# A hybrid attention and retention layer on eight cores: when weights and constants are loaded, where the first scores stand, and a re-priced order of the engines

## The chip, the cores and the metric

The kernel runs as one program on all 8 cores of one Trainium2 chip. Each core has five engines that run their own instruction streams and meet at semaphores: TensorE (PE, matrix products into the banks of PSUM, called ps0 to ps7), VectorE (DVE), ScalarE (ACT), GpSimd (POOL), and SyncE (SP), which here issues every DMA. The metric is the device time of the slowest core in microseconds (us), lower is better; the median over runs counts.

## The reference

Batch 4, 8192 tokens, width 1024, one layer. Half of the mixed width comes from attention, half from retention:

```python
h = rmsnorm(x, norm_g[l])
proj = jnp.einsum('bsd,de->bse', h, w_in[l])
aq, ak, av, az, rq, rk, rv, rz = jnp.split(proj, cuts, axis=-1)
#   512, 128, 128, 512, 256, 256, 512, 512 columns
a = sliding_window_attention(aq, ak, av, att_sinks[l]) * jax.nn.silu(az)
r = retention(rq, rk, rv, ret_gn_g[l]) * jax.nn.silu(rz)
mix = jnp.concatenate([a, r], axis=-1)
x = x + jnp.einsum('bse,ed->bsd', mix, w_out[l])
...
return rmsnorm(x, final_g)
```

Attention has 8 query heads of 64 over 2 key heads, a causal window of 128 keys, and a learned sink beside the scores in the softmax. Retention has 4 heads (64 wide for q and k, 128 for v) in chunks of 128 tokens: scores inside a chunk with a decay, a state carried from chunk to chunk (`state * chunk_decay + kv`), and a norm per head behind it.

## The kernel before

**Who does what.** A core takes one half (4096 tokens) of one sequence, as 32 main chunks of 128 tokens (`NM`). Retention's state at the start of that half comes from the 4096 tokens in front: those are the core's 32 prefix chunks (`NP`). A core with the first half of a sequence gets zeros for them, so that all eight do the same work. In the text the chunks of a core are numbered 0 to 31 (prefix) and 32 to 63 (main).

**A prefix chunk.** `load` brings x (128x1024 float32, into one of 7 slots xs). `front` squares and sums it on ScalarE (L681), takes the power -1/2 on GpSimd, and scales x into bf16 on ScalarE or VectorE (L527, L529). `T` transposes on TensorE (L702) and copies to hT (L513 on ScalarE, L515 on VectorE). `P` is the key projection of retention alone, 8 matmuls of 256 columns (L709), followed by the rotation of pairs (L751, L754, L520) with tables that GpSimd makes from cs_pre and dk_pre (`st_gen`, from the tiles gate and dkt). `G` adds the chunk's keys times its normalised x to a sum in four PSUM banks (L950), and behind the last prefix chunk `GT` and `GF` turn this sum into the state by transposes and one product with the value weights.

**A main chunk.** `P` projects attention's queries (L715, weights Wb, and rk's part of Wa), keys, values, and retention's q, k, v (L715, L709, weights Wa); `P2` the two gates (L709, weights Wb) with a tanh in ScalarE (L845, L848). `SC` makes the scores of attention against this chunk and the one before (four matmuls of 512 columns, L875), their exponentials on ScalarE (L878), and the causal selection on GpSimd (L884). `R` transposes retention's q and k by a DMA (L859), `scT` makes its scores (L894), `PV` multiplies the probabilities by the values (L908), `OR` makes retention's output and `KV` updates the state (L936). `M` transposes the mixture by a DMA, `O` is the output projection (L1030) with the residual and the last norm (L1039 and below), `store` writes. From chunk 34 on hT comes by DMA transposes (L692) instead of TensorE.

**Weights and constants.** All weights arrive in float32 in three staging tiles (wstage0 to wstage2) and are cast to bf16 by ScalarE (L596, L593 for the output weights) or, for the output weights, by GpSimd too; the value weights by VectorE (L617 to L622). A staging tile is free again when its cast is done. `load_wk` brings retention's key weights in two loads at the very start. `load_wr` brings each of 8 row blocks of the rest in two loads of 1280 columns; the second half of a row block holds one part of the attention queries and all of the gates. Load i is issued at step `-4 + (30*i)//15` or, if less, `-4 + i*(NP-2)//15`. `load_wo` brings the output weights in 8 loads, steps NP-6 to NP+1. The constants of the main part (gn_col, sinks, cdtab, masks, causal, fg_rep: 1.05 MB) are loaded by `emit_late_consts` at step NP-12, together with their first use: VectorE's work on the sinks and gains (L570 to L578), ScalarE's scaling of fg_rep (L580).

**What sets the order.** The stages are emitted step by step. In step t the list `order` (L31) is gone through, and each stage runs for chunk t minus its offset:

```python
order=[("T", None, -1), ("load", -9, -3), ("tload", -3, -4), ("R", None, 0), ("M", None, 2), ("store", None, 4), ("GF", 2, None),
       ("PV", None, 1), ("OR", None, 1), ("KV", None, 1), ("O", None, 3), ("G", 1, None), ("SC", None, 0),
       ("T", -2, None), ("P", -1, -1), ("scT", None, 0), ("P2", -1, -1),
       ("GT", 1, None), ("front", -4, -3)],
```

Behind that stands a planner, `Sched.schedule`. It plays the whole program with an estimated cost for every instruction (`estimate_costs`, L162 to L212) and picks the next instruction that can start earliest; TensorE and SyncE keep their order of emission (window 1), the other three may take any of the next 64. Where an instruction may run on two engines (copies, casts, the scaling of x), the one where it would end first gets it. So a change of a cost changes both the order in an engine's queue and who does a copy. On the chip each engine then runs its queue strictly in that order, and an instruction that waits holds up all behind it; SyncE's DMA issues are such a queue too. Dependencies are kept per buffer (`Buf`); before, a matmul on weights waits for all eight row blocks of the tile.

## Time and profile before

| | before |
|---|---|
| time, median of 3 runs | 655.32 us (654.82 to 656.1) |
| profiled execution: span of the slowest core | 651.8 us (the eight: 645.2 to 651.8) |
| time of a run outside the span | 3.5 us |
| TensorE busy | 589.0 us, 90% |
| VectorE busy | 506.3 us, 78% |
| ScalarE busy | 382.9 us, 59% |
| GpSimd busy | 202.5 us, 31% |
| DMA | 102.25 MB, 157 GB/s on the mean |
| from 20 to 80 us: TensorE, VectorE, DMA | 48.25, 55.22 of 60 us; 0.99, 329 GB/s |
| from 185 to 600 us: TensorE | 413.58 of 415 us |

The span is that of one profiled execution on its slowest core; the timed median lies 3.5 us above it. The share of the whole span mixes three parts: the start and the prefix (to about 117 us, where the first main projections start), four main chunks in which the pipeline fills and the prefix's sum is turned into the state (to about 185 us), and then the steady part, in which a chunk takes about 15.6 us (168.05 to 185.24 is the last longer one). Rows of the timeline give the start, the duration, the engine, the operation with output and input tile, and behind a bar the idle time in front of it and what ended it.

### The profile page before, as it was taken

Reading aid. Unit: us, or ns where it says so; the run is one execution under the profiler, and the core shown is the slowest. Engines: PE = TensorE matmul, PEld = TensorE weight load, DVE = VectorE, ACT = ScalarE, POOL = GpSimd, SP = SyncE. Lnnn points to the kernel's source line nnn. Section 1 sums busy time; section 2 is a strip of 40 time slices with the busy share of each in tenths; the row PEclk is TensorE's granted clock in tenths of the full one; section 3 lists DMA queues with packets and bytes.
Section 4 is the critical chain, followed back from the end, with each engine's and each line's share of the span. In section 5 each row is a group of like instructions: output and inputs, shape, how many; then the busy total and the mean of one; then the engine's idle time right before and its main releaser. Section 6 shows DMA issues by size and latency. Waiting matters only on the chain.

```text
span 651.8 us, 18763 instructions; the slowest of 8 cores (645.2 to 651.8 us)
## 1 busy us (share of the span) xinstructions
PE 589.0 (90%) x4999; PEld 357.0 (55%) x4999; DVE 506.3 (78%) x1000; ACT 382.9 (59%) x650; POOL 202.5 (31%) x261
## 2 busy tenths in 40 slices
PE   0597839988899999999999999999999999999983
PEld 0465526645556655555666655555555556665531
DVE  1799948646688888788887888888988788887774
ACT  4688857774456655555556565665665655564431
POOL 2755423122223223222233232232322232222231
PEclk9999969999899999999999999999999999999988
DMA  8999997842446655646445556575454455434232
GB/s 188 339 312 340 325 317 250 267 112 66 98 104 132 135 137 138 171 116 147 130 131 130 132 130 136 125 154 162 121 149 133 131 132 130 122 81 99 60 97 98
DMA packets 122216, 102.25 MB, mean 157 GB/s; under 512 B 101376, under 2 KB 101760, under 8 KB 122112
## 3 DMA queue, kind: packets, MB, share of 16 engines
q1 hardware_dynamic: 122112, 101.06, 57.2%
q8 instruction: 42, 0.69, 0.4%
q14 instruction: 62, 0.51, 0.3%
HBM read 59.88 MB, written 16.78 MB: 118 GB/s over the span
## 4 chain that ended last, share of the span: by engine, by line
PE 77%; DMA 6%; DVE 5%; issue 4%; ACT 3%; POOL 3%; SPq 1%; DVEq 0%; POOLq 0%; ACTq 0%
PE ps L709 35%; PE ps L1030 16%; PE ps L715 10%; PE ps L875 4%; PE ps L908 2%; DMA wstage<-w_o 2%; DMA fg_rep_s<-fg_rep 2%; DMA dkt<-dk_pre 2%; PE ps L950 2%; SPq L500 1%; PE ps L996 1%; PE ps L894 1%; PE ps L936 1%; PE ps L992 1%; POOL tb L663 1%
## 5 line engine op out<-in xcount | busy, mean ns | idle before, releaser
L709 PE MATMUL ps<-Wa,hT 128*128 128x512 bf16 (+2 forms) x1032 | 165.5, 314 | 4.2 <-DVE hT L515 2.6
L709 PEld LDWEIGHTS ps<-Wa,hT 128*128 128x128 bf16 x1032 | 87.8, 99 | 60.9 <-issue 4.9
L1030 PE MATMUL ps<-Wo,mixT 128*128 128x512 bf16 x512 | 118.7, 386 | 1.4 <-DVE mixT L515 1.4
L709 PE MATMUL ps<-Wb,hT 128*128 128x512 bf16 x512 | 115.7, 379 | 0.6 <-ACT sqk L782 0.6
L884 POOL TENSOR_SCALAR_AFFINE_SELECT PT<-PT 128x1024 bf16<-128x1024 bf16 x63 | 76.7, 1224 | 49.7 <-ACT PT L878 49.6
L1030 PEld LDWEIGHTS ps<-Wo,mixT 128*128 128x128 bf16 x512 | 49.5, 99 | 56.6 <-issue 5.4
L1003 POOL TENSOR_TENSOR gns<-gns,neghalf 128x4 f32<-128x4 f32 x32 | 33.6, 1049 | 145.6 <-DVE gns L1001 119.4
L709 PEld LDWEIGHTS ps<-Wb,hT 128*128 128x128 bf16 x512 | 48.6, 98 | 54.3 <-issue 1.4
L878 ACT ACTIVATE PT<-ps,negC 128x1024 bf16<-128x1024 f32 x64 | 70.7, 1111 | 12.7 <-PE ps L715 11.6
L681 ACT ACTIVATE junk<-xs 128x1025 bf16<-128x1025 f32 x64 | 67.7, 1057 | 9.7 <-DMA xs<-x_all 7.9
L1039 ACT ACTIVATE junk<-yy 128x1025 bf16<-128x1025 f32 x32 | 34.0, 1063 | 59.9 <-DVE yy L1034 25.3
L684 POOL TENSOR_TENSOR stat<-stat,neghalf 128x1 f32<-128x1 f32 x64 | 41.7, 659 | 75.0 <-ACT junk L681 66.0
L715 PEld LDWEIGHTS ps<-hT,Wb 128*128 128x128 bf16 x1024 | 60.8, 99 | 7.2 <-issue 1.1
L715 PE MATMUL ps<-hT,Wb 128*128 128x128 bf16 x1024 | 63.7, 221 | 0.0
L845 ACT ACTIVATE gate<-ps 128x512 f32<-128x512 f32 x64 | 38.2, 597 | 39.2 <-PE ps L709 18.4
L1041 POOL TENSOR_TENSOR stat<-stat,neghalf 128x1 f32<-128x1 f32 x32 | 17.8, 557 | 136.7 <-ACT junk L1039 81.7
L1034 DVE TENSOR_TENSOR yy<-ps,xs 128x512 f32<-128x512 f32 x64 | 44.0, 687 | 8.7 <-PE ps L1030 6.0
L513 ACT ACTIVATE Sbfp<-Sst 128x256 bf16<-128x256 f32 x30 | 12.5, 417 | 64.5 <-DVE Sst L941 64.5
L848 DVE SCALAR_TENSOR_TENSOR gate<-gate,ps 128x512 f32<-128x512 f32 x64 | 43.6, 681 | 6.3 <-ACT gate L845 5.5
L1050 DVE SCALAR_TENSOR_TENSOR yy<-yy,stat,fg_rep_s 128x1024 f32<-128x1024 f32 x31 | 41.2, 1329 | 4.7 <-POOL stat L1041 3.9
L875 PE MATMUL ps<-aqT,kTa 128*128 128x512 bf16 x128 | 34.3, 379 | 6.8 <-DVE mix L923 3.6
L751 DVE TENSOR_TENSOR rotu<-ps,tb 128x512 f32<-128x512 f32 x48 | 33.0, 687 | 8.3 <-PE ps L709 7.5
(127 smaller groups left out, 931.1 us busy)
## 6 DMA issues: line engine op xcount, KB each, us to landing
xs<-x_all SPq DMA_DIRECT2D x64, 512.0 KB, 8.2
out<-yy SPq DMA_DIRECT2D x31, 512.0 KB, 3.3
wstage<-w_r SPq DMA_DIRECT2D x16, 640.0 KB, 13.7
tb<-tabs SPq DMA_DIRECT2D x32, 256.0 KB, 4.4
wstage<-w_o SPq DMA_DIRECT2D x8, 512.0 KB, 6.8
wstage<-w_k SPq DMA_DIRECT2D x2, 512.0 KB, 5.9
gate<-cs_pre SPq DMA_DIRECT2D x2, 512.0 KB, 13.1
fg_rep_s<-fg_rep SPq DMA_DIRECT2D x1, 512.0 KB, 13.1
```

Source lines behind the costliest of these rows:

```text
L681: S.add("act", lambda e: e.activation(out=junk[:, 0:D + 1], in_=xs[sx][:, 0:D + 1], func=AF.Square, accum_out=stat[st][:, 0:1]), reads=[b_ ...
L684: S.add("pool", lambda e: e.tensor_tensor(out=stat[st][:, 2:3], in0=stat[st][:, 0:1], in1=neghalf[:, 0:1], op=ALU.pow), reads=[b_stat[st], ...
L709: S.add("pe", lambda e, kb=kb: e.matmul(bank[:, c0:c0 + n], lhsT=hT[c % 2][:, kb * 128:(kb + 1) * 128], rhs=W[:, kb, w0:w0 + n], start=(kb ...
L715: S.add("pe", lambda e, kb=kb: e.matmul(bank[:, c0:c0 + 128], lhsT=W[:, kb, w0:w0 + 128], rhs=hT[c % 2][:, kb * 128:(kb + 1) * 128], start ...
L845: S.add("act", lambda e, bank=bank, gi=gi: e.activation(out=gate[s2][:, gi * 512:(gi + 1) * 512], in_=bank[:, 0:512], func=AF.Tanh, scale= ...
L848: S.add("dve", lambda e, bank=bank, gi=gi: e.scalar_tensor_tensor(out=gate[s2][:, gi * 512:(gi + 1) * 512], in0=gate[s2][:, gi * 512:(gi + ...
L875: S.add("pe", lambda e, bank=bank, sk=sk, g=g, first=first: e.matmul(bank[:, g * 512:(g + 1) * 512], lhsT=kTa[sk][g][:], rhs=aqT[s2][:], s ...
L878: S.add("act", lambda e, blk=blk, bank=bank: e.activation(out=PT[s2][blk][:], in_=bank, func=AF.Exp, bias=negC[s2][:, 0:1], scale=ATT_SCAL ...
L884: S.add("pool", lambda e, blk=blk, sgn=sgn, op=op: e.affine_select(out=PT[s2][blk][:], in_=PT[s2][blk][:], pattern=[[0, 8], [-sgn, 128]], ...
L1030: S.add("pe", lambda e, kb=kb, bank=bank, half=half: e.matmul(bank[:, 0:512], lhsT=mixT[s2][:, kb * 128:(kb + 1) * 128], rhs=Wo[:, kb, hal ...
L1034: S.add("dve", lambda e, bank=bank, half=half: e.tensor_tensor(out=yy[s2][:, half * 512:(half + 1) * 512], in0=bank[:, 0:512], in1=xs[sx][ ...
L1050: S.add("dve", lambda e: e.scalar_tensor_tensor(out=yy[s2][:, 0:D], in0=yy[s2][:, 0:D], scalar=st[:, 2:3], in1=fg_rep[:], op0=ALU.mult, op ...
```

## The change

The edit has six parts.

1. **Gates' weights.** The 16 loads of w_r shrink from 1280 to 768 columns (values, keys and values of attention in the even ones; retention's queries and attention's queries in the odd ones) and go out at steps `-4 + (26*i)//15`. The gates' columns come in 8 loads of 1024 columns of their own at steps NP-9 to NP-2.
2. **Output weights.** Four loads at step NP, four at NP+1, instead of one a step from NP-6 on.
3. **Constants.** They are loaded at step NP-6, and their first use stands at step NP-1. fg_rep has a load of its own (NP+1) with its own semaphore, and is scaled at NP+2.
4. **Start.** The two loads of key weights are issued two steps later, behind two loads of x, and dkt goes ahead of the cs table, one step later than before.
5. **First scores.** In steps NP+1 and NP+2 (chunks 33 and 34) `SC` stands behind `P` and `scT`, just ahead of `P2`, instead of ahead of `P`.
6. **Planner and waits.** The costs are written anew (matmuls `n/2400 + 0.0024` us, ScalarE `0.068 + n*0.000833`, VectorE `0.07 + n*0.00104`, a tail behind each until the result is visible, DMA by bytes at 335 GB/s), fixed costs at single places go, and a matmul on weights waits only for its own row block and its own group of columns.

```diff
-WP = 1280
+WR = 2560
+WP = 1024
...
                     if e == "pe":
                         n = free_size(kw["rhs"]) if r.name == "matmul" else free_size(a[1])
-                        c = max(0.058, n / 2160.0) + (0.024 if n == 256 else 0.0)
+                        c = max(0.029, n / 2400.0 + 0.0024)
+                        tail = 0.17
                     elif e == "sp":
-                        c = 0.45
...
+                        c = 1.26 if r.name == "dma_start_transpose" else 0.45
...
                         if e == "act":
-                            c = 0.2 + n * 0.00083 + (0.09 if kw.get("scale") is not None else 0.0)
+                            c = 0.068 + n * 0.000833
                             if kw.get("accum_out") is not None:
-                                c += 0.2
+                                c, tail = 1.25, 0.0
...
                         elif e == "dve":
-                            c = 0.15 + n * 0.00104
+                            c = 0.07 + n * 0.00104
...
+                        elif r.name == "affine_select":
+                            c = 1.06
...
-    def schedule(self, window=40, lat=0.2, dma_lat=4.5, urgency=True, bin_us=0.5, bias=None, bias_pre=None):
+    def schedule(self, window=40, lat=0.07, rate=335e3, urgency=True, bin_us=0.5, bias=None, bias_pre=None):
...
-    b_Wa = b_Wa_k + b_Wa_rest
+    b_Wa_k, b_Wa_rest, b_Wak_v, b_Wrq, b_Wb, b_Wz, b_Wo = (
+        [Buf(f"{n}{k}") for k in range(8)] for n in ("Wak", "War", "Wkv", "Wrq", "Wb", "Wz", "Wo"))
...
-    consts_late = [(gn_col[:, 0:4], gn_d), (sinks, snk_d), (cdtab, cd_d), (masks, msk_d), (causal, cz_d), (fg_rep, fg_d)]
+    consts_late = [(gn_col[:, 0:4], gn_d), (sinks, snk_d), (cdtab, cd_d), (masks, msk_d), (causal, cz_d)]
...
-    def emit_late_consts():
+    def load_late_consts():
         for t, d_ in consts_late:
...
+    def emit_late_consts():
         S.add("dve", lambda e: e.tensor_scalar(out=sinks2[:], ...
...
+    def load_fg():
+        S.add("sp", dma(fg_rep[:, :], fg_d[:, :]), writes=[b_fgs], dmaq="fg")
+
+    def emit_fg():
         S.add("act", lambda e: e.activation(out=fg_rep[:], in_=fg_rep[:], func=AF.Copy, scale=math.sqrt(D)),
-              reads=[b_constB], writes=[b_fgs])
+              reads=[b_fgs], writes=[b_fgs])
...
-        S.add("sp", dma(st_t[:, :], wr_d[kb * 128:(kb + 1) * 128, part * WP:(part + 1) * WP]), writes=[b_st], dmaq=q)
+        lo, hi = ((0, 768), (768, 1536), (1536, 2560))[part]
+        S.add("sp", dma(st_t[:, 0:hi - lo], wr_d[kb * 128:(kb + 1) * 128, lo:hi]), writes=[b_st], dmaq=q)
         col = g_col[:, kb:kb + 1]
+        if part == 2:
+            cast(Wb[:, kb, B_AZ:WB], st_t[:, 0:1024], col, b_st, b_Wz[kb])
+            return
         if part == 1:
-            cast(Wb[:, kb, 256:WB], st_t[:, :], col, b_st, b_Wb[kb])
+            cast(Wa[:, kb, A_RQ:A_RK], st_t[:, 0:256], col, b_st, b_Wrq[kb])
+            cast(Wb[:, kb, B_AQ:B_AZ], st_t[:, 256:768], col, b_st, b_Wb[kb])
             return
...
-        cast(Wa[:, kb, 512:1024], st_t[:, 512:1024], col, b_st, b_Wa_rest[kb])
-        cast(Wb[:, kb, 0:256], st_t[:, 1024:1280], col, b_st, b_Wb[kb])
+        cast(Wa[:, kb, 512:768], st_t[:, 512:768], col, b_st, b_Wak_v[kb])
...
     for i in range(16):
-        w_tasks.setdefault(min(-4 + (30 * i) // 15, -4 + (i * (NP - 2)) // 15), []).append(
-            lambda i=i: load_wr(i // 2, i % 2))
+        w_tasks.setdefault(-4 + (i * 26) // 15, []).append(lambda i=i: load_wr(i // 2, i % 2))
     for i in range(8):
-        w_tasks.setdefault(NP - 6 + i, []).append(lambda i=i: load_wo(i))
+        w_tasks.setdefault(NP - 9 + i, []).append(lambda i=i: load_wr(i, 2))
+        w_tasks.setdefault(NP + i // 4, []).append(lambda i=i: load_wo(i))
...
-                  reads=[b_hT[c % 2]] + b_W, writes=[bb])
+                  reads=[b_hT[c % 2]] + b_W[kb::8], writes=[bb])
...
-            mm_tok(bank, bb, 0, Wb, b_Wb, w0, 512, c)
+            mm_tok(bank, bb, 0, Wb, b_Wz, w0, 512, c)
...
-                    reads=[b_mixT[s2]] + b_Wo, writes=[bb])
+                    reads=[b_mixT[s2], b_Wo[kb]], writes=[bb])
...
+    sc_late = [x for x in order if x[0] != "SC"]
+    at = [x[0] for x in sc_late].index("P2")
+    sc_late[at:at] = [x for x in order if x[0] == "SC"]
     for t in range(t_first, NT + 5):
-        if t == t_first:
+        if t == t_first + 2:
             load_wk(0)
             load_wk(1)
-        if t == t_first + 2:
+        if t == t_first + 3:
+            S.add("sp", dma(dkt[:, :], dk_d[:, :]), writes=[b_dkt], dmaq="dkt")
             load_cs(0)
-            S.add("sp", dma(dkt[:, :], dk_d[:, :]), writes=[b_dkt], dmaq="dkt")
         if t == 2 and NP > 16:
             load_cs(1)
-        if t == max(0, NP - 12):
+        if t == NP - 6:
+            load_late_consts()
+        if t == NP - 1:
             emit_late_consts()
+        if t == NP + 1:
+            load_fg()
+        if t == NP + 2:
+            emit_fg()
...
-        for name, off_pre, off in order:
+        for name, off_pre, off in (sc_late if NP < t <= NP + 2 else order):
```

SyncE's queue before, around the constants (step 20 of the prefix's 32); xs is a block of x (chunk c lies in slot c modulo 7), wstage a staging tile, and behind the arrow stands what is loaded:

```order
L500 DMA xs0<-x_all 128x1024
L500 DMA gn_col_s<-gn_col 128x4
L500 DMA sinks_s<-sinks_rep 128x8
L500 DMA cdtab_s<-cdtab 128x256
L500 DMA masks_s<-masks 128x512
L500 DMA causal_s<-causal01 128x512
L500 DMA fg_rep_s<-fg_rep 128x1024
L500 DMA wstage2<-w_r 128x1280
L500 DMA xs1<-x_all 128x1024
L500 DMA xs2<-x_all 128x1024
L500 DMA wstage0<-w_r 128x1280
```

The same queue after, around the constants, which now stand where the main part begins (xs3 is chunk 31, the last of the prefix):

```order
L510 DMA xs3<-x_all 128x1024
L510 DMA wstage0<-w_r 128x1024
L510 DMA xs4<-x_all 128x1024
L510 DMA wstage1<-w_r 128x1024
L510 DMA xs5<-x_all 128x1024
L510 DMA wstage2<-w_r 128x1024
L510 DMA gn_col_s<-gn_col 128x4
L510 DMA sinks_s<-sinks_rep 128x8
L510 DMA cdtab_s<-cdtab 128x256
L510 DMA masks_s<-masks 128x512
L510 DMA causal_s<-causal01 128x512
L510 DMA wstage0<-w_r 128x1024
```

The constants, now without fg_rep, have moved from behind chunk 28's x to behind chunk 33's and stand between the gates' loads, which are the ones of 1024 columns; all loads of w_o come later still.

TensorE's queue before, at the scores of chunk 33 (L875), behind the state update of chunk 32:

```order
L936 MATMUL ps<-rv2,qkp 128x128 x4
L875 MATMUL ps<-aqT1,kTa0_0 128x512
L875 MATMUL ps<-aqT1,kTa0_1 128x512
L875 MATMUL ps<-aqT1,kTa1_0 128x512
L875 MATMUL ps<-aqT1,kTa1_1 128x512
L715 MATMUL ps<-hT0,Wb 128x128 x32
L715 MATMUL ps<-hT0,Wa 128x128 x8
L709 MATMUL ps<-Wa,hT0 128x128 x8
L709 MATMUL ps<-Wa,hT0 128x512 x16
L769 MATMUL ps<-sqq0,ones_bf 128x512
L894 MATMUL ps<-qkT1 128x128 x4
L709 MATMUL ps<-Wb,hT0 128x512 x16
```

The same place after:

```order
L956 MATMUL ps<-rv2,qkp 128x128 x4
L735 MATMUL ps<-hT0,Wb 128x128 x32
L735 MATMUL ps<-hT0,Wa 128x128 x8
L729 MATMUL ps<-Wa,hT0 128x128 x8
L729 MATMUL ps<-Wa,hT0 128x512 x16
L789 MATMUL ps<-sqq0,ones_bf 128x512
L914 MATMUL ps<-qkT1 128x128 x4
L895 MATMUL ps<-aqT1,kTa0_0 128x512
L895 MATMUL ps<-aqT1,kTa0_1 128x512
L895 MATMUL ps<-aqT1,kTa1_0 128x512
L895 MATMUL ps<-aqT1,kTa1_1 128x512
L729 MATMUL ps<-Wb,hT0 128x512 x16
```

The four matmuls of the scores stand behind the projections of the next chunk, its norm sums (L789) and retention's scores (L914), and just ahead of the gates' projection; everything else keeps its place. Chunk 34 has the same move; from chunk 35 on TensorE's order is that of before.

ScalarE's queue before, where the evictions of chunk 32 (kTa, sqk, aqT, sqq, Vaug) start:

```order
L593 ACTIVATE Wo<-wstage2 128x1024
L527 ACTIVATE hh1<-xs5,stat1 128x1024
L593 ACTIVATE Wo<-wstage0 128x1024
L513 ACTIVATE kTa3_0<-ps 64x128
L782 ACTIVATE sqk0<-ps 128x128
L596 ACTIVATE Wo<-wstage1,gn_col_s 128x1024
L513 ACTIVATE aqT0<-ps 128x512
L823 ACTIVATE sqq0<-ps 128x512
L513 ACTIVATE kTa0_1<-ps 64x128
L513 ACTIVATE Vaug0<-ps 128x2x64
```

The same place after:

```order
L612 ACTIVATE Wb<-wstage0,g_col_s 128x1024
L612 ACTIVATE Wb<-wstage1,g_col_s 128x1024
L523 ACTIVATE kTa3_1<-ps 64x128
L612 ACTIVATE Wb<-wstage2,g_col_s 128x1024
L802 ACTIVATE sqk0<-ps 128x128
L523 ACTIVATE aqT0<-ps 128x512
L612 ACTIVATE Wb<-wstage0,g_col_s 128x1024
L843 ACTIVATE sqq0<-ps 128x512
L523 ACTIVATE Vaug0<-ps 128x2x64
L612 ACTIVATE Wb<-wstage1,g_col_s 128x1024
```

Before, casts of the output weights stand ahead of these evictions; now casts of the gates' weights (Wb) stand ahead of them and between them.

## Rows read from the trace of the kernel before

**Rows 1.** The page, part 2: DMA busy tenths in 40 slices of the span.
```profile
DMA  8999997842446655646445556575454455434232
```

**Rows 2.** Stretches: us, busy us (instructions) by engine, PEclk, DMA share, GB/s.
```profile
20.00:80.00 60.00, 48.25 (x420) 33.24 (x418) 55.22 (x91) 48.91 (x73) 33.84 (x53) 1.00 0.99 329
...
85.00:90.00 5.00, 0.00 (x0) 0.00 (x0) 0.00 (x0) 0.44 (x2) 0.00 (x0) 0.65 0.99 329
...
105.00:110.00 5.00, 4.45 (x40) 3.04 (x38) 5.00 (x8) 4.44 (x7) 1.67 (x2) 1.00 0.39 100
...
165.00:175.00 10.00, 7.97 (x65) 5.88 (x66) 5.17 (x14) 4.55 (x9) 2.84 (x3) 0.83 0.52 129
...
185.00:600.00 415.00, 413.58 (x3564) 247.22 (x3563) 349.05 (x710) 244.56 (x433) 124.23 (x134) 1.00 0.53 132
```

**Rows 3.** Groups by form, 20 to 80 us: busy us, mean ns, idle before.
```profile
L709 PE MATMUL ps<-Wa,hT 128*128 128x256 bf16 x176 | 23.7, 279 | 4.1 <-DVE hT L515 2.6 <-ACT hT L513 1.5
```

**Rows 4.** Timeline, 0 to 30 us: start, duration, operation, idle before.
```profile
9.93 1.71 ACT L596 ACTIVATE Wa<-wstage,g_col_s 128x256 bf16<-128x256 f32 x4 [0.42 <-DMA wstage<-w_k]
...
13.27 1.06 ACT L681 ACTIVATE junk<-xs 128x1025 bf16<-128x1025 f32 x1 [0.59 <-DMA xs<-x_all]
...
16.41 0.61 POOL L663 TENSOR_TENSOR tb<-gate,dkt 128x256 f32<-128x256 f32 x1 [2.89 <-DMA dkt<-dk_pre]
...
19.62 1.91 PE L709 MATMUL ps<-Wa,hT 128*128 128x256 bf16 x8
```

**Rows 5.** Timeline, 78 to 96 us.
```profile
80.47 1.04 PE L709 MATMUL ps<-Wa,hT 128*128 128x256 bf16 x8
...
90.39 1.06 ACT L580 ACTIVATE fg_rep_s<-fg_rep_s 128x1024 f32<-128x1024 f32 x1 [4.95 <-DMA fg_rep_s<-fg_rep]
...
93.60 1.91 PE L709 MATMUL ps<-Wa,hT 128*128 128x256 bf16 x8
```

**Rows 6.** Chain of waits, 60 to 135 us: start, us, what.
```profile
77.17 13.13 DMA fg_rep_s<-fg_rep
```

**Rows 7.** Timeline, 103 to 141 us.
```profile
114.67 1.03 PE L709 MATMUL ps<-Wa,hT 128*128 128x256 bf16 x8
...
124.96 3.61 PE L709 MATMUL ps<-Wb,hT 128*128 128x512 bf16 x16
...
133.80 1.95 PE L715 MATMUL ps<-hT,Wb 128*128 128x128 bf16 x32
...
140.37 0.81 PE L709 MATMUL ps<-Wb,hT 128*128 128x512 bf16 x3
```

**Rows 8.** Tiles xs, then wstage: ns min/median/max, first to last start.
```profile
L529 DVE TENSOR_SCALAR mixT<-xs,stat x6: 737/746/1523, 34.9 to 108.2; 128x1024 bf16<-128x1024 f32 x6
...
L596 ACT ACTIVATE Wb<-wstage,g_col_s x16: 494/929/1365, 23.6 to 107.3; 128x256 bf16<-128x256 f32 x8, 128x1280 bf16<-128x1280 f32 x8
...
L500 SPq DMA_DIRECT2D wstage<-w_o x8: 327/328/437, 99.6 to 128.6; - x8
```

**Rows 9.** Timeline, 150 to 190 us.
```profile
152.14 1.23 PE L875 MATMUL ps<-aqT,kTa 128*128 128x512 bf16 x4 [1.21 <-DVE mix L923]
...
154.07 2.30 ACT L878 ACTIVATE PT<-ps,negC 128x1024 bf16<-128x1024 f32 x2
...
155.30 2.48 POOL L884 TENSOR_SCALAR_AFFINE_SELECT PT<-PT 128x1024 bf16<-128x1024 bf16 x2 [0.44 <-ACT PT L878]
...
167.02 1.19 PE L875 MATMUL ps<-aqT,kTa 128*128 128x512 bf16 x4 [2.42 <-DVE mix L923]
...
168.05 3.26 PE L715 MATMUL ps<-hT,Wb 128*128 128x128 bf16 x32
```

**Rows 10.** Timeline, 178 to 188 us.
```profile
179.76 0.65 PE L908 MATMUL ps<-Vaug,PT 128*128 128x65 bf16 x16
...
182.02 0.69 DVE L923 TENSOR_TENSOR mix<-ps,gate 128x512 bf16<-128x512 f32 x1
...
184.37 1.03 PE L875 MATMUL ps<-aqT,kTa 128*128 128x512 bf16 x4
```

## The prediction of the time after the change

> **What bounds the kernel now.** I read the slices of the span first, then the busy time by stretch, then the chain of waits, and last the timeline where the chain named something. The slices, 16.3 us each, show the DMA engines at 0.9 and more up to the sixth and at 0.4 to 0.6 in most later ones [rows 1]: the load is in the first 100 us. By stretch: from 185 to 600 us TensorE is busy 413.58 of 415 us at full clock; nothing the change does there can gain, it can only lose. From 20 to 80 us, in the prefix, TensorE has 48.25 of 60 us, VectorE 55.22, and the DMA engines run at 0.99 and 329 GB/s [rows 2]. In those 60 us TensorE does 22 key projections (176 matmuls of 256 columns, 8 each), one per prefix chunk: 2.73 us a chunk [rows 3]. Two limits lie close together there: VectorE's own work, 55.22/22 = 2.51 us a chunk, and the bytes.
>
> The chain of waits has one piece that is no work at all: 13.13 us on the landing of fg_rep [rows 6]. In the timeline the projection of chunk 22 starts at 80.47 and that of chunk 23 at 93.60, 13.1 us instead of 2.73, because the constants' first use (ACT's scaling of fg_rep at 90.39, and VectorE's on the sinks) stands in those engines' order in front of the next chunks and waits for a load queued behind all others [rows 5]. TensorE, VectorE and ScalarE rest, yet the DMA engines keep 329 GB/s [rows 2]: so removing the stall pays only if the bytes shrink too. After it, chunks 23 to 31 come at (114.67-93.60)/8 = 2.63 us each [rows 5, 7].
>
> **The change part by part.** I number chunks 0 to 31 (prefix) and 32 to 63 (main); P(c) is the start of c's projection.
>
> Start. Two x blocks now go ahead of the two key-weight loads, and the POOL powers of the first chunks ahead of the table building, which today waits for dkt until 16.41 [rows 4]. The fourth load lands at 13.27 at the latest (ScalarE begins on it then), and that is now the second weight load; four casts take 1.71, so P(0) can start at about 15.2 instead of 19.62. A gain of 4.4; bounds 0 (tables late, 16.41 again) and 6.
>
> Bytes. Up to and with the last x, before: 34 x blocks of 0.524 MB, 15 w_r loads of 0.655, 2.2 of key weights and tables, 1.05 of constants, 30.9 MB. After: 34 x, 16 w_r loads of 0.393, 2 gate loads of 0.524, 2.2 of the rest, 27.4 MB. The 3.5 MB less are 10.7 us at 329 GB/s. The DMA engines fall idle at about 105 us (0.39 and 100 GB/s from 105 to 110) [rows 2], with 31.5 MB in by then. Chunk 31's x is the 25.3rd MB after the change: 105 - 6.2/0.329 = 86 us.
>
> Pace. With the bytes out of the way the prefix runs at VectorE's pace. Its instructions are the same (28 scalings, one copy more). Bounds: 2.51 (no idle at all) and 2.73 (as today). I take 2.63, the measured pace after the stall, where x lay ready. P(31) = 15.2 + 31 x 2.63 = 96.7, against 114.67 [rows 7]: 18.0 us earlier, between 14.8 (2.73) and 21.7 (2.51). The stall's 10.4 us and the start's 4.4 are in this difference. x of chunk 31 at 86 leaves 10 us, as much as the six or so steps from x to projection need.
>
> The constants are now used about one chunk before the main part; their 0.5 MB lie behind x of 33 and three gate loads, so they land at about 95, as VectorE gets to them. At most 2 us of a new stall; I put 0.
>
> One instruction of VectorE differs with its neighbours: scaling x takes 0.746 us in the median and up to 1.523 [rows 8]. The Trainium skill (SBUF — State Buffer, Who interferes with whom) says that VectorE's two-port modes and GpSimd lock each other out of a shared port pair for a whole instruction; that speaks against the change, since the same 34 powers and 32 table pieces of POOL now fall into a shorter prefix. By the rule the worst is 28 x 0.78 = 22 us, all of the gain; by the row, with more than half of them at 0.75, it is little. The same skill (DMA: Bandwidth & Descriptors, Rules for kernel authors) asks for 1 MiB or more per DMA, and w_r loads shrink from 0.66 to 0.39 MB; the trace reaches 329 GB/s with loads of 0.52 and 0.66 queued, so I expect no loss, and cannot exclude it at 0.39.
>
> Gates' weights. Eight loads of 0.524 MB, six of them behind the last x. Behind chunk 31's x come 6.5 MB (8 gate loads, 2 x, constants, 3 tables): 19.9 us, and a cast of about 1.15 us (between 0.494 for 256 columns and 1.365 for 1280 [rows 8]): 107 us. Today the gate projections of chunk 32 start 124.96 - 114.67 = 10.3 us after P(31) [rows 7]; after, at 107.0. A tie; I add 0.5 of wait, bounds 0 and 8 (rival 2). Who is behind it: all of TensorE's order, and in ScalarE's queue the evictions of chunk 32, which now stand between the casts.
>
> Output weights. Eight loads, now on SP between x, tables and transposes of chunks 32 and 33. Queued behind the last one, which waits for the cast of the fifth, is the transpose of chunk 34's hT, needed only some 20 us later. Their use is unchanged. Cover: the projections of chunks 33 and 34; I add 0.5, bounds 0 and 5.
>
> Scores of 33 and 34 behind the projections of the next chunk. Today TensorE waits 1.21 us at the scores of 33 and 2.42 at those of 34 (for VectorE's reading of the banks of PV), and after the second wait the 32 matmuls of the next projection take 3.26 us instead of 1.95: the granted clock is 0.83 from 165 to 175, part of it at the lower level [rows 2, 7, 9]. 1.21 + 2.42 + 1.31 = 4.9 us go, if the projections (133.80 to 140.37, 6.6 us [rows 7]) cover the bank. What is late next is PV itself: after the scores come 0.45 us, two exponentials (2.30), and the second selection (half of 2.48) = 4.0 us [rows 9]; TensorE has scores and gates, about 1.0 + 3.6 less 0.1 of overlap = 4.5, in that time. Half a microsecond of slack, twice, with other evictions in ScalarE's queue: I add 0.6, bounds 0 and 4.9.
>
> New order of engines in the steady part. TensorE's is unchanged; VectorE gives copies to ScalarE. The critical spot is the scores' bank: last PV matmul about 180.4, VectorE's reading of it ends at 182.71, scores at 184.37, 1.66 us of slack [rows 10]. One gate product (0.69) now stands before it: 1.0 left. 0 us, bounds -0.5 and +25 (rival 4).
>
> Sum: -18.0 - 4.9 + 0.5 + 0.5 + 0.6 = -21.3. The profiled span is 651.8, so 630.5; the timed median lies 3.5 us above the span (655.32), so 634.0.
>
> **Rivals.** 1: VectorE runs at its floor and nothing new waits: -21.7 - 4.9 = -26.6, 628.7. For it: the bytes leave 10 us. Against: even at 0.99 DMA VectorE idled 8%.
> 2: the weights are late. Three staging slots, in-order SP and ScalarE: today's eight w_o loads take 99.6 to 128.6, 3.6 us each [rows 8]. At that pace the gates' loads end at 86 + 8 x 3.6 = 115, 8 us after they are wanted: 641.5. Against: at the bytes' pace they need 2.5.
> 3: half of it doesn't do what it says: pace stays 2.73 (+3.1) or the scores' wait only moves to PV (+4.3 at most): 637 to 638.
> 4: slower. The new order puts VectorE's PV reading, or ScalarE's evictions, behind something late in each steady chunk. From the point where VectorE reads the PV bank more than 1.0 us later than I count, TensorE pays; with 0.8 us in each of the 27 chunks from 185 us on the 21.3 are eaten; at 1 us it is 655.3 - 21.3 + 27 = 661. For it: the rewritten prices touch all of them; against: 1.0 us of slack, and ScalarE with 244.56 busy of 415 [rows 2].
>
> **Chances.** Forecast 0.49, rival 1 0.15, rival 2 0.16, rival 3 0.12, rival 4 0.08 (of it 0.02 near no change). Own range of the forecast 630 to 638. For 8 in 10: down to 626 (most of rival 1) and up to 644 (rivals 2 and 3). A difference of 0.2% is about what this kernel's measurement can tell: faster 0.92, same 0.02, slower 0.06.
>
> **What would show it.** P(31) near 97 and no idle stretch with full DMA near 85; first gate projection at 107 without a wait on w_r; scores of 33 and 34 without a wait on VectorE, and no drop of the granted clock behind them; TensorE full in the steady part, as today. I am wrong if P(31) is above 101, if gates wait several us on weights, or if any steady chunk shows idle TensorE.

## The result, and the profile after

The changed kernel takes 648.64 us (median of 4 runs, 648.25 to 649.09) against 655.12 (median of 4 runs, 654.82 to 656.1): a ratio of 0.9901, 95% interval 0.9877 to 0.9926. That is 6.5 us faster, where 21.3 were forecast, and outside the range of 626 to 644. Every time from here on is the median of a kernel's runs without those in which the cores of a die, or of both, ran at a lower granted clock and took some per cent longer.

The profiled execution has a span of 646.7 us on its slowest core, core 0. The rows of before are those of core 3 (651.8 us), so I read core 3 after as well; its span is 646.4. The page of after, parts 1 and 2, core 0:

```profile
PE 592.5 (92%) x4999; PEld 359.0 (56%) x4999; DVE 505.8 (78%) x962; ACT 394.3 (61%) x698; POOL 202.4 (31%) x259
...
DMA  7999988963535555655454565564655555533332
```

Against [rows 1], the DMA engines are at 0.8 in the sixth slice (0.9 before) and at 0.9 and 0.6 in the eighth and ninth (0.8 and 0.4): part of the bytes has moved out of the prefix and behind it. By stretch on core 3 (us, busy us and instructions of PE, PEld, DVE, ACT, POOL, granted clock, DMA share, GB/s):

```profile
20.00:32.00 12.00, 8.40 (x56) 5.78 (x55) 9.04 (x15) 8.36 (x15) 6.34 (x11) 1.00 1.00 337
...
20.00:80.00 60.00, 48.73 (x395) 33.53 (x394) 53.47 (x91) 45.52 (x77) 32.94 (x48) 0.97 0.99 313
...
85.00:90.00 5.00, 4.51 (x41) 2.93 (x40) 4.79 (x9) 3.48 (x7) 1.70 (x3) 1.00 1.03 323
...
158.00:165.00 7.00, 7.00 (x43) 3.14 (x42) 1.74 (x4) 2.31 (x3) 2.04 (x2) 0.68 0.40 76
...
185.00:600.00 415.00, 414.83 (x3564) 247.40 (x3562) 350.14 (x671) 257.49 (x474) 126.94 (x133) 1.00 0.55 131
```

Against [rows 2]: from 85 to 90 us nothing stands still any more, the last stretch is as full as it was, and a new hole shows in the clock, 0.68 from 158 to 165. From 20 to 80 us the DMA share is 0.99 as before, with 313 GB/s instead of 329. The timeline of core 3 places the steps:

```profile
14.87 1.91 PE L729 MATMUL ps<-Wa,hT 128*128 128x256 bf16 x8
...
20.01 1.06 ACT L701 ACTIVATE junk<-xs 128x1025 bf16<-128x1025 f32 x1 [3.26 <-DMA xs<-x_all]
...
82.19 1.04 PE L729 MATMUL ps<-Wa,hT 128*128 128x256 bf16 x8
...
84.37 1.04 PE L729 MATMUL ps<-Wa,hT 128*128 128x256 bf16 x8
...
104.01 1.04 PE L729 MATMUL ps<-Wa,hT 128*128 128x256 bf16 x8
...
111.53 1.15 ACT L612 ACTIVATE Wb<-wstage,g_col_s 128x1024 bf16<-128x1024 f32 x1 [1.79 <-DMA wstage<-w_r]
...
113.30 1.89 PE L729 MATMUL ps<-Wa,hT 128*128 128x512 bf16 x8 [1.59 <-ACT sqq L843]
115.24 3.62 PE L729 MATMUL ps<-Wb,hT 128*128 128x512 bf16 x16
...
143.75 1.95 PE L735 MATMUL ps<-hT,Wb 128*128 128x128 bf16 x32
...
151.90 1.06 ACT L701 ACTIVATE junk<-xs 128x1025 bf16<-128x1025 f32 x1 [3.96 <-DMA xs<-x_all]
152.95 0.58 ACT L523 ACTIVATE aqT<-ps 128x512 bf16<-128x512 f32 x1
...
154.37 0.58 PE L789 MATMUL ps<-sqq,ones_bf 128*128 128x512 bf16 x1 [4.32 <-ACT kTa L523]
156.98 0.68 DVE L917 TENSOR_TENSOR scD<-ps,causal_s 128x512 bf16<-128x512 f32 x1
157.81 1.01 PE L895 MATMUL ps<-aqT,kTa 128*128 128x512 bf16 x2 [1.58 <-DVE scD L917]
158.62 5.56 PE L729 MATMUL ps<-Wb,hT 128*128 128x512 bf16 x16
...
173.13 0.59 PE L895 MATMUL ps<-aqT,kTa 128*128 128x512 bf16 x2 [0.74 <-DVE scD L917]
```

P(c) and gates(c) are the starts on TensorE of chunk c's projection and of its gates' projection. The difference to before, along core 3, is a ledger of the change. The last column is the mean difference of the eight cores:

| point | before | after | difference | all cores |
|---|---|---|---|---|
| P(0) | 19.62 | 14.87 | -4.8 | -4.7 |
| P(4) | 31.70 | 31.43 | -0.3 | -0.9 |
| P(22), last before the constants' stall | 80.47 | 82.19 | +1.7 | -0.1 |
| P(23) | 93.60 | 84.37 | -9.2 | -9.4 |
| P(31) | 114.67 | 104.01 | -10.7 | -10.2 |
| gates(32) | 124.96 | 115.24 | -9.7 | -10.4 |
| P(34) | 153.21 | 143.75 | -9.5 | -10.0 |
| gates(34) | 159.78 | 158.62 | -1.2 | -2.7 |
| P(36) | 185.24 | 182.65 | -2.6 | -3.7 |
| P(63) | 607.48 | 603.50 | -4.0 | -4.8 |
| span | 651.8 | 646.4 | -5.4 | -5.6 |

Two things take nearly all that is missing. The prefix gives 10.7 us instead of 18.0. From gates(32) to P(36), where 3.8 were to be gained, 7.1 are lost, and the largest step of that is between P(34) and gates(34), 8.3 us.

**What happens in chunk 34.** Read the timeline above from its last rows back. TensorE stands 4.32 us at L789 for ScalarE's evictions of P(34). ScalarE stands in front of them, 3.96 us, at the square of x(37), the norm of three chunks later, because x(37) isn't there; only after it comes aqT. Before, x(37) was issued at 148.56, even a little later than now, and its square ran at 153.01, when P(34) had not yet started (153.21). So x(37) has not become late: P(34) moved forward by 9.5 us, and x(37) by 1.1. SyncE's own timeline says why it doesn't move (start, us, operation):

```profile
133.50 0.33 SPq L510 DMA_DIRECT2D wstage<-w_o  x1
138.25 1.44 SPq L712 DMA_TRANSPOSE hT<-hh  x1
...
146.17 1.22 SPq L712 DMA_TRANSPOSE hT<-hh  x1
147.49 0.51 SPq L510 DMA_DIRECT2D xs<-x_all  x1
```

The last issue of w_o goes out at 133.50 only; the transposes of hT(34) and hT(35) and the x of 36 and 37 queue behind it. Between 133.83 and 138.25 SyncE issues nothing at all. Its instructions from 134 to 138 us (count, ns each, first and last start):

```profile
L348 SPq EVENT_SEMAPHORE  x73: 17/17/17, 134.0 to 138.0; - x73
```

In front of an hT transpose the queue executes one wait for each matmul that read the old hT, about 55 ns apart. The row has 73 of the 80 that start from 133.9 to 138.2, and 81 more stand in front of the transpose of hT(35), from 142.1 to 146.1. Before had them too: 80 from 129.1 to 133.0, between its last w_o issue at 128.6 [rows 8] and its transpose of hT(34) at 133.09. There they had slack.

The 8.3 us between P(34) and gates(34) are four things. The norm sums (L789) start 10.62 us behind P(34) instead of 6.13, by the wait of 4.32: 4.5 us. TensorE waits 1.58 more for VectorE's reading of the bank of retention's scores (scD, L917). The four matmuls of the scores, 1.9 us, stand here now by part 5 and stood ahead of P(34) before, so they are only moved. The last 0.4 is the slower start of the matmuls behind the wait. And behind gates(34) comes a loss that the 8.3 don't hold: the gates' 16 matmuls take 5.56 us instead of 3.6, at a granted clock that is partly at the lower of its levels (0.68 on the mean). From P(34) to P(36) it is 38.9 us instead of 32.0.

### The profile page after: what moved, and what is told of

Its sections match the earlier page's. It is cut to its first block, busy times and chain, and to the rows that moved or that the text cites. A ratio compares the mean times of both kernels' runs of the same rounds, so it can differ in the third digit from the quotient of the medians.

```text
span 646.7 us, 18839 instructions; the slowest of 8 cores (642.0 to 646.7 us)
## 1 busy us (share of the span) xinstructions
PE 592.5 (92%) x4999; PEld 359.0 (56%) x4999; DVE 505.8 (78%) x962; ACT 394.3 (61%) x698; POOL 202.4 (31%) x259
## 4 chain that ended last, share of the span: by engine, by line
PE 79%; DVE 6%; DMA 6%; issue 4%; ACT 2%; POOL 1%; SPq 1%; DVEq 0%; POOLq 0%; ACTq 0%
PE ps L729 36%; PE ps L1050 17%; PE ps L735 10%; PE ps L895 4%; DMA wstage<-w_o 4%; PE ps L928 2%; PE ps L970 2%; PE ps L722 2%; DMA wstage<-w_k 1%; PE ps L1016 1%; PE ps L1012 1%; PE ps L956 1%; PE ps L914 1%; PE ps L789 1%; DVE rotu L771 1%
## 5 line engine op out<-in xcount | busy, mean ns | idle before, releaser
L729 PE MATMUL ps<-Wa,hT 128*128 128x512 bf16 (+2 forms) x1032 | 168.0, 317 | 3.4 <-DVE hT L525 2.7
L729 PEld LDWEIGHTS ps<-Wa,hT 128*128 128x128 bf16 x1032 | 89.1, 100 | 60.4 <-issue 4.1
L729 PE MATMUL ps<-Wb,hT 128*128 128x512 bf16 x512 | 117.8, 384 | 1.0 <-ACT sqk L802 0.9
L1050 PE MATMUL ps<-Wo,mixT 128*128 128x512 bf16 x512 | 117.4, 383 | 1.2 <-DVE mixT L525 1.2
L904 POOL TENSOR_SCALAR_AFFINE_SELECT PT<-PT 128x1024 bf16<-128x1024 bf16 x63 | 84.3, 1340 | 36.2 <-ACT PT L898 35.9
L1061 POOL TENSOR_TENSOR stat<-stat,neghalf 128x1 f32<-128x1 f32 x32 | 17.6, 550 | 236.2 <-ACT junk L1059 226.7
L704 POOL TENSOR_TENSOR stat<-stat,neghalf 128x1 f32<-128x1 f32 x64 | 38.4, 606 | 76.8 <-ACT junk L701 75.7
L735 PE MATMUL ps<-hT,Wb 128*128 128x128 bf16 x1024 | 62.4, 219 | 0.0
L530 DVE TENSOR_TENSOR mix<-gg,gns 128x512 bf16<-128x512 f32 x32 | 42.2, 1320 | 1.5 <-POOL gns L1023 1.3
L537 ACT ACTIVATE hh<-xs,stat 128x1024 bf16<-128x1024 f32 x29 | 33.3, 1147 | 11.1 <-POOL stat L704 11.1
```

The lines of the kernel that those rows point to most:

```text
L530: return {en: (lambda e: e.tensor_tensor(out=out, in0=in0, in1=in1, op=op)) for en in engines}
L704: S.add("pool", lambda e: e.tensor_tensor(out=stat[st][:, 2:3], in0=stat[st][:, 0:1], in1=neghalf[:, 0:1], op=ALU.pow), reads=[b_stat[st], ...
L729: S.add("pe", lambda e, kb=kb: e.matmul(bank[:, c0:c0 + n], lhsT=hT[c % 2][:, kb * 128:(kb + 1) * 128], rhs=W[:, kb, w0:w0 + n], start=(kb ...
L735: S.add("pe", lambda e, kb=kb: e.matmul(bank[:, c0:c0 + 128], lhsT=W[:, kb, w0:w0 + 128], rhs=hT[c % 2][:, kb * 128:(kb + 1) * 128], start ...
L904: S.add("pool", lambda e, blk=blk, sgn=sgn, op=op: e.affine_select(out=PT[s2][blk][:], in_=PT[s2][blk][:], pattern=[[0, 8], [-sgn, 128]], ...
L1050: S.add("pe", lambda e, kb=kb, bank=bank, half=half: e.matmul(bank[:, 0:512], lhsT=mixT[s2][:, kb * 128:(kb + 1) * 128], rhs=Wo[:, kb, hal ...
```

## Experiments on chunk 34

Theory A: the chain from the late w_o issue over SyncE's many waits and x(37) to ScalarE's in-order queue costs the 8 us. Rival: the retention's scores' bank, or the moved scores themselves, is what TensorE waits for, and clearing x(37) gains nothing. All kernels of this section keep the after kernel's order in every engine's queue but for the edit, except a3, where the planner orders anew.

**a1: one wait for each semaphore on SyncE.** The highest value wanted of a semaphore stands for all lower ones.

```diff
                 for op in stream:
+                    need = {}
                     for d in op.deps:
-                        if waited.get(d.queue, 0) < d.val:
+                        if eng == "sp":
+                            need[d.queue] = max(need.get(d.queue, 0), d.val)
+                        elif waited.get(d.queue, 0) < d.val:
                             e.wait_ge(sems[d.queue], d.val)
                             waited[d.queue] = d.val
+                    for q, v in need.items():
+                        if waited.get(q, 0) < v:
+                            e.wait_ge(sems[q], v)
+                            waited[q] = v
```

> The changed kernel, with one edit: ahead of a DMA, SyncE waits once for the latest value of each semaphore that it needs, instead of once for each instruction read. Today some 80 semaphore instructions stand in front of each hT transpose, 51 ns apart: 4.1 to 4.4 us of SyncE each. Order of all engines as in the changed kernel. Theory (the gain of the prefix is lost at chunk 34, since x of chunk 37 is loaded late behind two such transposes and eight loads of w_o, and its norm stands in ScalarE's, GpSimd's and VectorE's queues ahead of the evictions of projection 34): hT of 34 at 134 instead of 138.25, the load of x 37 at about 139.5 instead of 147.5, landed at 144; no idle time of TensorE ahead of the norm sums of 34 (4.3 us now), gates of 34 at about 151 to 153 instead of 158.6, no low clock there; time 641 to 643 us. Rival A (VectorE's own work, or the late place of the scores, holds chunk 34 up and the late x is only beside it): the x lands 8 us earlier, the gates of 34 stay within 1 us of 158.6, time 648. Rival B (SyncE is what bounds the whole pipeline a little): every chunk gets shorter, below 640 us.

Measured: 644.17 us, ratio 0.9825 (0.9796 to 0.9853) to the kernel before, 4.5 us under the change and above the 641 to 643 that I had expected. Its timeline, core 3, SyncE's queue and then the others:

```profile
132.62 1.23 SPq L719 DMA_TRANSPOSE hT<-hh  x1
...
140.67 0.52 SPq L517 DMA_DIRECT2D xs<-x_all  x1
```

```profile
145.82 1.06 ACT L708 ACTIVATE junk<-xs 128x1025 bf16<-128x1025 f32 x1 [1.87 <-DMA xs<-x_all]
...
148.29 0.38 PE L796 MATMUL ps<-sqq,ones_bf 128*128 128x512 bf16 x1 [0.78 <-ACT kTa L530]
...
151.73 0.59 PE L902 MATMUL ps<-aqT,kTa 128*128 128x512 bf16 x2 [2.28 <-DVE scD L924]
152.18 5.30 PE L736 MATMUL ps<-Wb,hT 128*128 128x512 bf16 x16
```

The transpose follows the last w_o issue (132.19) at once, x(37) is issued 6.8 us earlier, and TensorE's wait at the norm sums falls from 4.32 to 0.78. P(36) starts at 175.95 instead of 182.65, and the span of core 3 is 6.8 us shorter: all of the gain lies ahead of chunk 36. (The profiled execution is the fastest of its runs, 641.19; the medians' 4.5 us, or 5.0 by the two ratios, are the better figure.) The wait on scD grows to 2.28 us and the slow gates stay.

**a2: x(36) and x(37) ahead of the w_o loads** in SyncE's queue.

```diff
+        for slot in ("xs1", "xs2"):           # blocks 36 and 37
+            i = next(i for i in range(wo, len(sp)) if names[i].startswith(slot + "<-"))
+            sp.insert(wo, sp.pop(i))          # wo: place of the first w_o load
...
```

> The changed kernel, only SyncE's order edited: the loads of x 36 and x 37 stand ahead of the eight loads of w_o instead of behind them. The other engines' order is that of the changed kernel. Theory (late x of 37 holds the evictions of 34): x 37 has landed by 120, TensorE does not wait ahead of the norm sums of 34, gates of 34 at 151 to 154 instead of 158.6; time 641 to 644 us. hT of 34 still comes at about 138, or 2 us later because w_o lands later. Rival A (VectorE or the scores' place): gates of 34 stay at 158 to 159 us, time 648. Rival C (the loads of w_o are what counts, and two more loads ahead of them push hT of 34 and the output projection back): gates of 34 later than 158.6, time above 649.

**a6: the norm of chunk 37 later**: its square on ScalarE, its power on GpSimd and its scaling on VectorE behind the evictions of chunk 34.

```diff
+        i = next(i for i in range(fg, len(act)) if names[i] == "junk<-xs2")
+        j = next(i for i in range(fg, len(act)) if names[i].startswith("rv1<-"))
+        act.insert(j, act.pop(i))
...
```

> The changed kernel with three instructions moved: the square of x 37 (ScalarE), its power (GpSimd) and its scaling (VectorE) stand behind the evictions, the norm's power and the maximum of chunk 34, instead of ahead of them. SyncE is untouched, so x 37 still lands at about 152. Theory: the evictions of 34 start at 146 instead of 153, no idle time of TensorE ahead of the norm sums, gates of 34 at 151 to 154; the scaling of 37 moves to about 155 to 158, needed only by the transpose of about 180; time 641 to 644 us, the same as with x loaded early. Rival A: 648 us, gates of 34 at 158. Rival D (the late x costs its time in any case, now at hT of 37): gates of 34 early, and the same 6 us lost again by the projection of 37.

Measured: a6 645.46 us, ratio 0.985 (0.9826 to 0.9875). a2 has a single time that can be compared, 649.68 us, and so no verdict; its trace can be read. First a2, then a6, core 3:

```profile
155.67 0.59 PE L895 MATMUL ps<-aqT,kTa 128*128 128x512 bf16 x2 [3.77 <-DVE scD L917]
156.11 3.61 PE L729 MATMUL ps<-Wb,hT 128*128 128x512 bf16 x16
```

```profile
147.86 0.38 PE L789 MATMUL ps<-sqq,ones_bf 128*128 128x512 bf16 x1
...
152.38 0.59 PE L895 MATMUL ps<-aqT,kTa 128*128 128x512 bf16 x2 [3.48 <-DVE scD L917]
152.82 5.30 PE L729 MATMUL ps<-Wb,hT 128*128 128x512 bf16 x16
```

Neither has a wait at L789: with x(37) early, or with its norm out of the way, ScalarE is in time. P(36) comes at 178.21 in a2 and at 176.51 in a6, 4.4 and 6.1 us earlier than after on core 3, 2.1 and 4.2 on the mean of the eight cores (7.1 in a1). That the late x(37) makes the wait of 4.32 is so shown by three different edits.

That it costs the whole 8 us is not: the times fall by 4.5 us in a1 and 3.2 in a6, none of the three reached the 641 to 644 that I had expected, and a2's gates(34) start at 156.11, not at 151 to 154. Its two loads ahead of w_o cost time (TensorE waits 3.17 us ahead of P(33) for ScalarE's copy of yy, and that copy stands behind a cast that waits 3.14 us for its w_o load), so that P(34) starts 3.2 us later than after on the mean of the cores; rival C holds in that part. The first rival holds for the rest: the wait on scD is there in all of them, 2.3 to 3.8 us, the larger the less stands in front of it.

**a3: the change without its part 5** (the first scores where they were; the planner then orders the other engines anew).

```diff
-        for name, off_pre, off in (sc_late if NP < t <= NP + 2 else order):
+        for name, off_pre, off in order:
```

> The changed kernel without part 5: the scores of chunks 33 and 34 stand ahead of the next projection again, as before (the planner then orders the engines anew around it). My prediction gave part 5 a gain of 4.9 us, less 0.6. Theory (late x at chunk 34 hides it, since TensorE waits behind the projection for the evictions anyway): part 5 is worth 0 to 2 us as things are, time 648 to 650.5 us. Rival E (part 5 gave what I counted, and something else lost more): 652 to 654 us. Rival F (the late scores are what fails: TensorE meets VectorE's reading late, half filled, and the clock falls at the gates): 644 to 647 us.

Measured: 655.49 us, ratio 0.9996 (0.9978 to 1.0015), above my 648 to 650.5 and above both rivals. The other five parts together, in the order that the planner then gives, are worth nothing without it. Timeline, core 3:

```profile
152.51 1.06 ACT L701 ACTIVATE junk<-xs 128x1025 bf16<-128x1025 f32 x1 [4.07 <-DMA xs<-x_all]
153.57 0.58 ACT L1020 ACTIVATE osq<-ps 128x512 f32<-128x512 f32 x1
155.08 1.01 PE L895 MATMUL ps<-aqT,kTa 128*128 128x512 bf16 x2 [7.87 <-DVE gg L1025]
```

x(37) is as late as after, and here retention's norm of the head (osq) stands behind its square, with the scores, still ahead of P(34), behind that: 7.87 us of TensorE standing. Part 5 was worth 655.49 - 648.64 = 6.9 us (6.2 by the two ratios) here, because it let TensorE do P(34) in that time. That is its worth beside an x(37) that doesn't move; its worth without that, which I had forecast, no run shows.

## Experiments on the prefix and on the parts alone

The kernels from here on replace each of the 93 DMA transposes by a plain copy of the same bytes, so they leave the transposition out of the computation. p_before and p_after are the two kernels in this form, with every engine's order as it is in the versions with transposes, and the others are read against them.

```diff
-        S.add("sp", lambda e: e.dma_start_transpose(out=out.rearrange("p (k t) -> p k t", k=8), in_=in_),
+        S.add("sp", lambda e: e.dma_start(out=out, in_=in_),
...
```

> A baseline. The kernel before, with plain copies of the same size in place of its 93 DMA transposes, which leaves out the transposition of hT, qkT and mixT from chunk 34 on; the order of every engine is that of the kernel before. The prefix has no DMA transpose, so it should run as before: chunk 23 at 93 to 94 us, chunk 31 at 114 to 115, main chunks of 15.55 us; time 650 to 656 us, since a plain copy lands no later. If it lands much earlier, only the chunks from 33 to 36 get shorter.

> A baseline. The changed kernel with the same plain copies in place of the DMA transposes (their transposition is left out). Theory: the late x of chunk 37 is SyncE's matter and stays, TensorE idles 4 us ahead of the norm sums of chunk 34; the distance to the first baseline is that of the two kernels, 5 to 8 us less. Rival (the transposes' own time delays x of 37): without them the idle time is under 1 us and the distance 10 us or more.

Measured: p_before 655.3 us, ratio 0.9995 (0.9975 to 1.0015); p_after 646.2, ratio 0.9857 (0.9833 to 0.9881), 9.1 us apart where I had expected 5 to 8. P(31) and P(36) of core 3 lie at 115.20 and 186.77 in the one, at 103.49 and 178.59 in the other. The prefix is that of the originals (P(31) 10.2 us earlier on the mean of the cores in both pairs); at chunk 34 the copies come sooner (x(37) is issued at 144.32), so p_after keeps 8.2 us where after kept 2.6. The wait is smaller and has the same place:

```profile
151.26 0.38 PE L789 MATMUL ps<-sqq,ones_bf 128*128 128x512 bf16 x1 [2.22 <-ACT kTa L523]
...
154.71 1.01 PE L895 MATMUL ps<-aqT,kTa 128*128 128x512 bf16 x2 [2.29 <-DVE scD L917]
```

**p_b3: part 4 (the start) alone, on before.**

> The first baseline (plain copies instead of DMA transposes) with the start alone changed: two blocks of x ahead of the key weights, dkt ahead of the table. Theory (what the start gains is gone by chunk 4, since the same bytes lie ahead of x of chunks 3 and 4, whose norms start at 20.0 and 21.4 us in both kernels): chunk 0's projection at 15 instead of 19.6, chunk 4's at 31 to 32 as before, time within 1 us of the baseline. Rival (my prediction: 4.4 us earlier all the way): 4 us under the baseline.

Measured: 654.58 us, ratio 0.9976 (0.9947 to 1.0005), no difference that can be told. P(0) starts 3.5 us earlier (16.59), P(4) 1.8 us (30.34), and P(22) 2.4 us later (83.42). P(31) is at 112.04 on core 3, but on the mean of the eight cores at 113.2 in both kernels. In after the same: 4.8 us at P(0) and 0.3 at P(4). The square of x(3) starts at 20.01 and in before at 19.98, since the same bytes have to come in first: the loads change places and the fourth chunk can't come sooner.

**p_b1: the constants' first use alone, on before**, moved to step NP-3, and the scaling of fg_rep 20 instructions back on ScalarE (the edit has 20, not the 24 of the expectation).

```diff
+    def use_late_consts():
...
+        if t == NP - 3:
+            use_late_consts()
```

> The first baseline (plain copies instead of DMA transposes), with the constants' loads where they were (step NP-12) and only their first use moved: VectorE's work on the sinks and gains is emitted at step NP-3, and ScalarE's scaling of fg_rep stands 24 instructions later in its queue. Theory (the 10.7 us that the prefix gained in the changed kernel are this stall and nothing else; the narrower weights add nothing): the projection of chunk 23 starts about 2.5 us after that of 22, chunk 31's at 104 to 105 instead of 114.67; time 4 to 10 us under the first baseline. Rival (my prediction: removing the stall pays only if the bytes shrink too): x of chunks 24 to 31 is late, the prefix ends at 110 or later, 0 to 4 us under the baseline.

Measured: 654.81 us, ratio 0.998 (0.9967 to 0.9993).

```profile
86.62 1.04 PE L711 MATMUL ps<-Wa,hT 128*128 128x256 bf16 x8
...
88.81 1.04 PE L711 MATMUL ps<-Wa,hT 128*128 128x256 bf16 x8
...
107.37 1.04 PE L711 MATMUL ps<-Wa,hT 128*128 128x256 bf16 x8
```

These are P(22), P(23) and P(31). The stall of [rows 5] is gone, 13.1 us between two projections are 2.2, on all cores and with not one byte less. P(22) is 5.6 us later than in p_before (the planner orders the prefix anew around the moved work), so P(31) gains 7.8 us. Of these 4.1 are left at P(34) and 3.1 at P(36). But core 3 flatters it: on the mean of the eight cores P(31) gains 4.4 us, where the whole change gains 10.2, and P(34) and P(36) gain 1.1 and 1.2. The time falls by 0.5 to 1.3 us (against p_before's median, and by its own ratio), not by the 4 to 10 of my theory. So the stall doesn't need fewer bytes to go, and that much of my prediction was wrong; that it pays in time without them is not shown. What takes the gain between P(31) and P(34) I did not test.

**q3: parts 1 and 2 with the finer waits, on before.**

> The first baseline (the kernel before with plain copies, 655.45 us) with parts 1 and 2 of the change alone: narrow loads of w_r, the gates' columns in loads of their own from step NP-9, w_o at NP and NP+1, and matmuls that wait for their own row block; constants, start, scores and prices as before. Theory (the weights alone give little; the stall stays, only shorter since less is queued ahead of fg_rep): the stall ends at 87 to 90 instead of 91, chunk 31 at 109 to 113; and the eight loads of w_o queued ahead of the transposes delay chunk 34 or its successor; time 651 to 656 us. Rival (the weights are the larger half of the gain): 648 us or less.

Measured: 659.58 us, ratio 1.005 (1.003 to 1.007): slower, which I had not expected. Its stretch of 56 to 80 us on core 3:

```profile
56.00:80.00 24.00, 15.72 (x109) 9.81 (x107) 17.53 (x31) 18.68 (x32) 11.01 (x15) 0.84 0.96 314
```

VectorE works 17.53 of 24 us there (21.17 in p_after), and TensorE waits twice for its copy of hT, 3.5 and 3.7 us: old prices and new loads give an order with things behind one another, and P(22) at 88.36. This isn't where the time goes, though. The stall behind P(22) is shorter, and P(31) is 4.3 us earlier than in p_before (2.6 on the mean of the cores). The loss comes next, in the first main projection, and most of it on other cores. On core 2, the slowest, whose span is 658.4 us (core 3 has 654.0), ScalarE and then TensorE:

```profile
116.56 1.15 ACT L597 ACTIVATE Wb<-wstage,g_col_s 128x1024 bf16<-128x1024 f32 x1 [2.18 <-DMA wstage<-w_r]
117.61 1.00 ACT L514 ACTIVATE hT<-ps 128x1024 bf16<-128x1024 bf16 x1
...
118.98 3.57 PE L720 MATMUL ps<-hT,Wb 128*128 128x128 bf16 x32 [4.50 <-ACT hT L514]
```

The copy of hT(32) stands in ScalarE's queue behind a cast of the gates' weights that waits 2.18 us for its load: my rival 2, of which the changed kernel meets little (1.79 us, ahead of an eviction) and this one more. At gates(32) the mean of the cores is 1.9 us later than in p_before, at P(36) 3.2.

**p_b2: part 6's prices alone, on before; p_c1: the whole change with the old prices.** Both let the planner order anew, with the costs of the one or the other.

> The first baseline (the kernel before with plain copies in place of its DMA transposes, transposition left out) with part 6 alone: the new prices of the planner, and matmuls that wait only for their own row block. Loads, constants, start and scores as before. Theory: nothing in the steady part (TensorE is full there), the stall of the constants stays; within 1.3 us (0.2%) of the baseline's 655.45. Rival (my rival 4): the new order costs TensorE something in each steady chunk, 658 us or more. Rival (the new prices are worth something by themselves, at the filling of the pipeline): 650 to 653 us.

> The second baseline (the changed kernel with plain copies, 646.54 us) with the planner's old prices and fixed costs; all other parts as changed, the finer waits too. Theory (the new prices add nothing of their own; the late x of chunk 37 is SyncE's matter): the steady part as full, time within 2 us of 646.5. Rival (the new prices put chunk 37's norm ahead of the evictions of 34, the old ones would not): no idle time there, 641 to 644 us. Rival (the parts only work with the new prices): above 650 us.

Measured: p_b2 656.1 us, ratio 0.9997 (0.9978 to 1.0016); p_c1 650.6, ratio 0.9914 (0.9882 to 0.9947). The prices do nothing for the time with the old loads, and are worth about 4 us (650.6 - 646.2) with the new ones. The place is the prefix and its end, P(22) at 87.65 and

```profile
119.83 0.27 PE L787 MATMUL ps<-sqk,ones_bf 128*128 128x128 bf16 x1 [4.87 <-ACT sqk L793]
```

an eviction of chunk 32 behind a cast of the output weights. In the steady part the new prices win a little: from 185 to 600 us TensorE is busy 413.58 of 415 us in p_before and 413.50 in p_c1 (old prices), 414.38 in p_b2 and 414.36 in p_after (new ones), and from P(36) to P(63) it is 422.3 and 422.7 us on the mean of the cores with the old, 421.3 and 421.4 with the new. p_b1, with the old prices and another order, lies between (414.26 and 421.9).

**q1 and q2: VectorE or bytes?** Theory: up to chunk 22 VectorE sets the pace, since the work on the value weights is packed there (8 loads, 0.67 + 0.31 + 0.74 us each). Rival: the DMA's bytes set it. q1 gives VectorE the row sum of each value load two more times (+1.34 us eight times, 10.7 us); q2 lets 12 of the w_r loads bring only half their columns (2.4 MB less), and so leaves these weights out.

```diff
+                    for j in range(2):
+                        e.tensor_reduce(**dict(r.kw, out=vextra[:, (2 * k + j) * 4:(2 * k + j + 1) * 4]))
```

```diff
-        S.add("sp", dma(st_t[:, 0:hi - lo], wr_d[kb * 128:(kb + 1) * 128, lo:hi]), ...
+        half = (hi - lo) // 2 if part < 2 and kb >= 2 else hi - lo
+        S.add("sp", dma(st_t[:, 0:half], wr_d[kb * 128:(kb + 1) * 128, lo:lo + half]), ...
```

> The second baseline (the changed kernel with plain copies in place of its DMA transposes, transposition left out) with more work for VectorE alone: the row sum of the value weights (0.67 us) is taken three times, at each of the 8 loads of value weights; order and loads unchanged. Seven of them lie ahead of chunk 22: 9.4 us of VectorE. Theory (VectorE sets the pace up to chunk 22, the bytes are only just ahead): chunk 22 starts at 88 to 91 instead of 81.65 and chunk 31 at 111 to 114 instead of 103.49. Rival (the bytes set it, and VectorE's idle tenth takes the work up): chunk 22 at 82 to 84, and the DMA engines as full as before.

> The second baseline with fewer bytes alone: the 12 loads of w_r from the third row block on bring 384 of their 768 columns (0.2 MB less each, 2.4 MB or 7.3 us at 329 GB/s; the casts read what the staging tile holds, so half of these weights are left out); order of the engines and prices unchanged. Theory (VectorE sets the pace): chunk 22 within 1.5 us of 81.65, the DMA engines at 0.85 to 0.95 instead of 0.99 between 32 and 80 us. Rival (the bytes set it): chunk 22 at 75 to 77, and chunk 31 at 97 to 99.

Measured, one run each: q1 654.87 us, q2 646.65 (p_after 646.2). Stretches of core 3 and P(22), of p_after, q1, q2 in this order:

```profile
56.00:80.00 24.00, 20.22 (x163) 13.43 (x161) 21.17 (x38) 19.20 (x33) 13.39 (x18) 0.93 1.00 310
...
81.65 1.04 PE L729 MATMUL ps<-Wa,hT 128*128 128x256 bf16 x8
```

```profile
56.00:80.00 24.00, 18.77 (x155) 13.07 (x156) 21.72 (x40) 18.04 (x32) 12.32 (x17) 0.93 0.79 238
...
88.77 1.04 PE L730 MATMUL ps<-Wa,hT 128*128 128x256 bf16 x8
```

```profile
56.00:80.00 24.00, 20.46 (x164) 13.72 (x162) 22.20 (x40) 19.53 (x32) 12.63 (x18) 0.93 0.88 263
```

More work on VectorE puts P(22) back by 7.1 us (seven of the eight loads, 9.4 us, lie ahead of it) and P(31) by 8.3, most of the 10.7 added, and lets the DMA share fall to 0.79. Fewer bytes bring the share to 0.88 and move P(22) by 1.0 us (80.67). The eight cores agree: 7.6 us back at P(22) in the one, 0.5 forward in the other, on the mean. In the changed kernel VectorE sets the pace up to chunk 22, as far as one profile of each can show it, and the DMA's share of 1.00 is a queue that is kept full, not a limit that is reached. For the kernel before this was not tested.

**p_a1 and p_d1: the one wait of a1 in this form, and with it the scores one place further ahead**, in front of retention's scores.

```diff
-    at = [x[0] for x in sc_late].index("P2")
+    at = [x[0] for x in sc_late].index("scT")
```

> The second baseline (the changed kernel with plain copies, 646.54 us) with SyncE waiting once per semaphore ahead of a DMA. Theory: x of chunk 37 lands some 8 us earlier, the 2.2 us of idle time of TensorE ahead of the norm sums of chunk 34 go, the wait on VectorE at the scores of 33 stays (2.3 us, up to 3.8); 1.5 to 3 us under the baseline, 643.5 to 645. It is the baseline of the next kernel. Rival: SyncE's waits count in every chunk, 641 or less.

> The kernel p_a1_sp_one_wait with the scores of chunks 33 and 34 one place earlier: behind the projections and norm sums of the next chunk, but ahead of retention's scores instead of behind them. Theory (the second half of attention's scores waits for the bank that VectorE's masking of retention's scores frees, a wait that took the place of the one removed): the 2.3 to 3.8 us ahead of the scores of 33 and the 0.7 ahead of those of 34 go, the gates of 34 at full clock; 2 to 4 us under p_a1_sp_one_wait. Rival (retention's scores now wait for attention's exponentials, which free the same banks): the wait only moves, within 1 us of it. Rival (VectorE is what is late, whatever the bank): the same, and the wait turns up at PV of 33.

Measured: p_a1 640.27 us, ratio 0.9756 (0.9721 to 0.979), 5.9 us under p_after where I had expected 1.5 to 3; p_d1 641.01, ratio 0.9768 (0.9737 to 0.98), the same as p_a1. First p_a1, then p_d1:

```profile
149.91 0.59 PE L902 MATMUL ps<-aqT,kTa 128*128 128x512 bf16 x2 [1.21 <-DVE scD L924]
150.36 3.61 PE L736 MATMUL ps<-Wb,hT 128*128 128x512 bf16 x16
```

```profile
152.61 0.38 PE L921 MATMUL ps<-qkT 128*128 128x128 bf16 x4 [0.92 <-ACT PT L905]
```

In p_a1 the wait at the scores is 1.21 us and the gates run at full clock. Its time is the one that the rival gave (641 or less), but not for the rival's reason: P(36) is 6.2 us earlier than in p_after and the span of core 3 the same 6.2 us shorter, so SyncE's waits cost nothing in the chunks behind. In p_d1 the wait moves to retention's scores, for a bank that ScalarE's exponentials still read: nothing is won by this order.

**The version that beats both.** a1, the change with SyncE's merged waits, computes all of the reference: 644.17 us against 655.12 before and 648.64 after, its interval to the kernel before (0.9796 to 0.9853) wholly below that of the change (0.9877 to 0.9926).

## Why the prediction was wrong, step by step

The direction was right, and so was the removal of the constants' stall. The size was not: the pace of the prefix was taken too fast, and the largest error is a wait that I had no term for.

- **Start: right at P(0), gone by chunk 4.** 14.87 against 15.2 forecast. The gain of 4.4 should not have been carried to P(31) as if the pace were free of the x that come later: ScalarE waits 3.26 us for x(3), and from 20 to 32 us the DMA engines are busy at 1.00 while VectorE works 9.04 of 12 us. p_b3 shows that the start is worth nothing alone.
- **The constants' stall: right.** P(22) to P(23) takes 2.2 us instead of 13.1, as much as the whole gain of the prefix. p_b1 shows that the stall goes with all bytes in place, but keeps only 4.4 of the 10.2 us at P(31) on the mean of the cores; how much of the rest is bytes and how much order stays open.
- **Pace: the step that failed in the prefix.** "I take 2.63, the measured pace after the stall", for all 31 chunks. After the change P(0) to P(22) takes (82.19 - 14.87)/22 = 3.06 us a chunk and P(22) to P(31), where x lies ready and VectorE has little of the weights, (104.01 - 82.19)/9 = 2.42, less than what I had called the floor. Together 89.1 us for 31 chunks instead of 81.5. The floor of 2.51 was a mean over chunks with and without weights, and no bound for either. Miss: 7.3 us. Most of it lies at the very start: against 15.2 and 2.63 us a chunk, P(4) is 5.7 us late already, by the wait for x; P(22) is 9.1 late, at 2.82 us a chunk from P(4) on, where VectorE has the value weights; the last nine chunks win 1.8 back.
- **VectorE and GpSimd on one port: the row was the right one.** Scaling x takes 0.735 to 1.105 us, with medians of 0.742 to 0.745. By the Trainium skill (SBUF — State Buffer, Who interferes with whom), VectorE in a two-port mode and GpSimd lock each other out for a whole instruction. By the sum that I gave for it all of the prefix's gain would have gone, and 10.7 us are there; whether the few slow ones, up to 1.105, are such locks no run here shows. The smaller loads of w_r ran at 313 GB/s instead of 329 at the same share, and q2 shows that bytes didn't set the pace up to chunk 22.
- **Gates' weights: a tie, as forecast** (P(31) to gates(32) 11.2 us, 10.3 before). TensorE waits 1.59 us for ScalarE's eviction (sqq), which stands behind a cast that waited 1.79 us for its w_r load. So rival 2's late loads came, but cost 0.9 us and not 8; q3 meets more of them.
- **Output weights: the step that failed in the main part.** "Queued behind the last one ... is the transpose of chunk 34's hT, needed only some 20 us later. I add 0.5, bounds 0 and 5". I followed SyncE's queue for one instruction. Behind hT(34) stand the x of 36, hT(35) and the x of 37, and behind x(37), in order, ScalarE's evictions of chunk 34. That cost 4.5 of the 8.3 us between P(34) and gates(34), a wait that a1, a2 and a6 each remove or cut to 0.78, and 3.2 to 4.5 us of the time by a6 and a1. How much of it is w_o's later place and how much SyncE's many waits is open: no run has the old place of w_o in the changed kernel, and with the waits merged (a1) the late w_o costs little. The upper bound should have been this.
- **First scores: the size came by luck, and the wrong wait was named.** 4.9 - 0.6 = 4.3 was the forecast, 6.2 to 6.9 measured with a3, though the planner's other order is in that difference too, and the worth comes from the wait for x(37) that it covers. By the forecast's own terms almost nothing was won: 1.21 + 2.42 + 1.31 = 4.9 us before, 1.58 + 0.74 of waits and 1.95 of slow gates, 4.3, after. "What is late next is PV": it is the bank of retention's scores, read by scD, 1.58 us after and 1.2 to 3.8 in the variants. The drop of the granted clock that I wanted to be rid of came back one stage later.
- **Steady part: right.** 414.83 of 415 us; rival 4 didn't come. From P(36) to the end the change gains 2.8 us more, which I had at 0, and 1.9 on the mean of the cores. About 1 us of it goes with the new prices' order in the steady part (p_b2 and p_c1); the rest lies behind P(63) and was not taken apart.

With the numbers of core 3: 21.3 forecast, less 7.3 of the prefix, 0.4 of the gates, 10.9 between gates(32) and P(36) (from -3.8 to +7.1), and 2.8 more gained behind them, is 5.5, against 5.4 in the span.

## What to carry to other kernels

Take the pace of a stretch from one with the same mix of work on the slowest engine, not from a neighbour, and ask for each engine near 90% what happens to the rest when its work is packed closer. When a load is put later in an in-order queue, follow everything behind it in the queue to its last user, and then what stands behind that user in its own queue. A busy share near 1.00 on the DMA engines didn't say here whether they were the limit: the first four chunks waited for x, and up to chunk 22 fewer bytes moved next to nothing. Add to the suspected work or take bytes away, and see which one moves the end. And read every core before one core's gain is believed: core 3 showed 7.8 us at P(31) for p_b1 and the eight cores 4.4, and the loss of q3 lay mostly on cores that I had not looked at.

## What the runs showed of the hardware

- A wait that is already fulfilled is not free on SyncE: 73 of them took 4.0 us (134.0 to 138.0). Merged per semaphore (a1), 0.43 us lie between the last w_o issue and the transpose instead of 4.75, and the time is 4.5 us less than that of the change (5.9 in the form with copies).
- The granted clock fell behind some of the short waits of TensorE in chunk 34. With 4.32 and 1.58 us of waits the gates' matmuls took 5.56 us, with 2.22 and 2.29 (p_after) 4.68, with 0.78 and 2.28 still 5.30, with 1.21 alone 3.61. But a single wait of 3.48 (a6) was followed by 5.30, and one of 3.77 (a2) by 3.61. What decides between these six cases I can't say.
